# Input in two halves, sums of squares added before the matmul, and experts chosen by ranks

## What was changed

- The input xT and the first half of the first u unit are each loaded in two halves, with a semaphore of their own. The gains of the q and k norms come with the second part of the constants; three small loads on ScalarE's queue go. The first part of the constants has 112 columns fewer.
- The warm-up has five matmuls instead of six. VectorE adds the squares of the eight blocks of columns down to two, TensorE sums two blocks instead of eight, after the first u block. The second u block is also projected from the raw input and scaled on VectorE.
- The wait for the scaled C stands at its first use (outputs of the first two pairs, first turned query on ScalarE), not ahead of the dense steps.
- The group and the two experts are chosen by ranks: how many other logits are larger, or equal with a lower index. The maxima, one-hots and differences for the weights come after the choice, and the rest of the weights after the gathered input is taken. Counting places takes two matmuls in place of three.

```diff
 def sync_of_first_layer(sp):
     sp.dma_start(con[:, 0:NCONST1], A["constants"][:, 0:NCONST1]).then_inc(con_in, 16)
-    sp.dma_start(x_turned, A["xT"]).then_inc(xT_in, 16)
-    sp.dma_start(ring[:, 0, 0:2048], A["front"][0, :, 0:2048]).then_inc(u_half, 16)
+    for n in range(2):
+        sp.dma_start(x_turned[:, 4 * n:4 * n + 4, :], A["xT"][:, 4 * n:4 * n + 4, :]).then_inc(xT_in[n], 16)
+    for n in range(2):
+        sp.dma_start(ring[:, 0, 1024 * n:1024 * n + 1024], A["front"][0, :, 1024 * n:1024 * n + 1024]).then_inc(u_block_in[n], 16)
...
 def scalar_of_first_layer(act):
-    for c, name in enumerate(("q_norm_w", "k_norm_w")):
-        act.dma_start(qkw[:, 3 * c:3 * c + 3, :], A[name][0, :, 0:16].partition_broadcast(P)).then_inc(misc_in, 16)
-    act.dma_start(qk_col, A["qk_columns"]).then_inc(misc_in, 16)
     act.dma_start(posi[:, :], A["att_positions"]).then_inc(misc_in, 16)
...
-    for j in range(1, 4):
+    for j in range(2, 4):
         take_u(j)
...
-    act.wait_ge(c_scaled, 1)
-    act.wait_ge(misc_in, 64)
+    act.wait_ge(con2_in, 16)
...
                 tq.to_read(act, s)
+                if s == 0:
+                    act.wait_ge(c_scaled, 1)
...
 def tensor_of_first_layer(pe):
     pe.wait_ge(con_in, 16)
-    for n in range(6):
+    for n in range(5):
         pe.matmul(banks[7][:, 0:256], ident, con[:, 0:256], start=True, stop=True)
-    for k in range(KD):
-        pe.wait_ge(sq_done, k // 2 + 1)
-        ins = pe.matmul(tp.tile(TP_X)[:, 0:256], C("ones"), squares[:, 256 * k:256 * k + 256], start=(k == 0), stop=(k == KD - 1))
-    tp.filled(ins, TP_X)
+
+    def sum_of_squares():
+        pe.wait_ge(sq_added, 3)
+        for k in range(2):
+            ins = pe.matmul(tp.tile(TP_X)[:, 0:256], C("ones"), squares[:, 256 * k:256 * k + 256], start=(k == 0), stop=(k == 1))
+        tp.filled(ins, TP_X)
...
-            elif s == 1:
+            elif s == 2:
                 pe.wait_ge(hT_ready, k + 1)
-            ins = pe.matmul(pj.tile(s)[:, 0:256], w[:, m, k, :], (hT if s else raw)[:, k, :], ...)
+            ins = pe.matmul(pj.tile(s)[:, 0:256], w[:, m, k, :], (raw if s < 2 else hT)[:, k, :], ...)
...
-    for m in range(4):
+    project_u(0, 0)
+    sum_of_squares()
+    for m in range(1, 4):
         project_u(0, m)
...
-    pe.wait_ge(c_scaled, 1)
     for h in range(STEPS):
...
 def gains_onto_input():
-    dve.wait_ge(xT_in, 16)
     for k in range(KD):
+        dve.wait_ge(xT_in[k // 4], 16)
         dve.tensor_scalar(raw[:, k, :], x_turned[:, k, :], normw[:, k:k + 1], None, ALU.mult).then_inc(raw_ready, 1)
+    for n in range(2):
+        dve.wait_ge(sq_done, 2 * n + 2)
+        a, b = (squares[:, 512 * m:512 * m + 512] for m in (2 * n, 2 * n + 1))
+        dve.tensor_tensor(a, a, b, ALU.add).then_inc(sq_added, 1)
+    dve.wait_ge(sq_added, 2)
+    dve.tensor_tensor(squares[:, 0:512], squares[:, 0:512], squares[:, 1024:1536], ALU.add).then_inc(sq_added, 1)

 def scale_rows():
     tp.after_read(dve, TP_X)
     link(dve, dve.reciprocal(rows1, rows1), rows1_ready)
     dve.wait_ge(raw_ready, KD)
+    scale_u(0)
     for k in range(KD):
         dve.tensor_tensor(hT[:, k, :], raw[:, k, :], rows1, ALU.mult).then_inc(hT_ready, 1)
-    pj.to_read(dve, PJ_U)
-    pj.emptied(dve.tensor_tensor(uT[:, 0, :], pj.tile(PJ_U)[:, 0:256], rows1, ALU.mult), PJ_U)
+    scale_u(1)
...
 def tensor_of_experts(pe):
-    pe.wait_ge(chosen, 1)
+    pe.wait_ge(chosen, 3)
     up, ones = C("upper"), C("ones")
-    pe.matmul(banks[5][:, 0:32], up, aexp[:, 0, :], start=True, stop=True)
-    pe.matmul(banks[5][:, 32:64], up, aexp[:, 1, :], start=True, stop=False)
-    pe.matmul(banks[5][:, 32:64], ones, aexp[:, 0, :], start=False, stop=True).then_inc(places_full, 1)
+    pe.matmul(banks[5][:, 0:64], up, none_and_chosen[:, 32:96], start=True, stop=False)
+    pe.matmul(banks[5][:, 0:64], ones, none_and_chosen[:, 0:64], start=False, stop=True).then_inc(places_full, 1)
...
 def vector_of_experts(dve):
-    def first_largest(onehot, x, largest, rev, n, tmp):
-        step(dve.tensor_tensor(tmp, x, b2(largest, n), ALU.is_equal))
-        step(dve.tensor_tensor(tmp, tmp, bc(rev.unsqueeze(1), [P, 2, n]), ALU.mult))
-        step(dve.tensor_reduce(top, tmp, AX.X, ALU.max))
-        step(dve.tensor_tensor(onehot, tmp, b2(top, n), ALU.is_equal))
+    def ranks(out, x, n, lower, beats):
+        larger, equal = beats[:, :, :, 0], beats[:, :, :, 1]
+        other, own = bc(x.unsqueeze(2), [P, 2, n, n]), bc(x.unsqueeze(3), [P, 2, n, n])
+        mark(dve.tensor_tensor(equal, other, own, ALU.is_equal), dve3)
+        link(dve, dve.tensor_tensor(larger, other, own, ALU.is_gt), dve3)
+        first = bc(lower.rearrange("p (e f) -> p e f", e=n).unsqueeze(1), [P, 2, n, n])
+        step(dve.tensor_tensor(equal, equal, first, ALU.mult))
+        step(dve.tensor_reduce(out, beats.rearrange("p i e v f -> p i e (v f)"), AX.X, ALU.add))
...
-    step(dve.tensor_reduce(gmax, lgg, AX.X, ALU.max))
-    first_largest(goh, lgg, gmax, C("rev4"), 4, gtmp)
+    ranks(grank, lgg, 4, C("lower4"), gbeaten)
+    step(dve.tensor_scalar(goh, grank, 0.0, None, ALU.is_equal))
     step(dve.tensor_tensor(prodg, lge, of_group, ALU.mult))
     step(dve.tensor_reduce(eg, prodg.rearrange("p i g e -> p i e g"), AX.X, ALU.add))
-    step(dve.tensor_reduce(m1, eg, AX.X, ALU.max))
-    first_largest(oh1, eg, m1, C("rev8"), 8, t8)
-    step(dve.scalar_tensor_tensor(out=eg2, in0=oh1, scalar=NEG, in1=eg, op0=ALU.mult, op1=ALU.add))
-    step(dve.tensor_reduce(m2nd, eg2, AX.X, ALU.max))
-    first_largest(oh2, eg2, m2nd, C("rev8"), 8, t8)
-    step(dve.tensor_tensor(s8, oh1, oh2, ALU.add))
-    dve.tensor_tensor(by_group(aexp), bc(s8.unsqueeze(2), [P, 2, 4, 8]), of_group, ALU.mult).then_inc(chosen, 1)
+    ranks(rank, eg, 8, C("lower8"), beaten)
+    for i in range(2):
+        dve.scalar_tensor_tensor(out=by_group(aexp)[:, i], in0=bc(rank[:, i].unsqueeze(1), [P, 4, 8]), scalar=2.0,
+                                 in1=of_group[:, i], op0=ALU.is_lt, op1=ALU.mult).then_inc(chosen, 1)
...
```

More of the change, by code:

```diff
@@ L30 @@
 HALF_PI = math.pi / 2
-CONST_WIDTHS = [("ident", 128), ("ones", 128), ("iota", 128), ("inv_freq", 8), ("halfpi", 1), ("eps", 1),
+CONST_WIDTHS = [("ident", 128), ("ones", 128), ("iota", 16), ("inv_freq", 8), ("halfpi", 1), ("eps", 1),
                 ("folds", 3), ("columns", 16), ("ssm_par", 96), ("norm_mix", 8),
                 ("none", 128), ("causal", 128), ("mask0", 512), ("mask1", 512), ("tri64", 64), ("slots", 32), ("upper", 128),
-                ("chunk0", 256), ("cos2", 64), ("sin2", 64), ("rev4", 4), ("rev8", 8),
+                ("chunk0", 256), ("cos2", 64), ("sin2", 64), ("lower4", 16), ("lower8", 64), ("qk_rows", 96), ("qk_columns", 6),
                 ]
@@ L70, in constants @@
     put("upper", (p <= np.arange(P)[None, :]) - PLACE0 * np.eye(P))
-    put("iota", np.arange(P)[None, :])
+    put("iota", np.arange(16)[None, :])
     put("chunk0", (np.arange(256) % 64 != 0)[None, :])
@@ L81, in constants @@
     put("ones", 1.0)
-    put("rev4", 4.0 - np.arange(4)[None, :])
-    put("rev8", 8.0 - np.arange(8)[None, :])
+    for n in (4, 8):
+        put(f"lower{n}", np.tri(n, n, -1).reshape(1, n * n))
     return c
@@ L189, in qk_columns, with qk_rows @@
     return np.concatenate([gains, gains], 1).T
+def qk_rows(inputs):
+    gains = np.concatenate([inputs["q_norm_w"][0], inputs["k_norm_w"][0]])[:, :16]
+    return np.broadcast_to(gains.reshape(1, 96), (P, 96))
 def column_layout(inputs):
     return np.concatenate([inputs[name][0].reshape(KD, P).T for name in ("norm_w", "d_skip")], 1)
-LAID_OUT = ("positions", "lam_re", "lam_im", "log_dt", "b_re", "b_im", "c_re", "c_im", "norm_w", "d_skip", "norm_mix_2")
+LAID_OUT = ("positions", "q_norm_w", "k_norm_w", "lam_re", "lam_im", "log_dt", "b_re", "b_im", "c_re", "c_im", "norm_w", "d_skip", "norm_mix_2")
 FRONT = ([(f"u{n}", "w_in", W1COLS["u"] + 512 * n, 8) for n in range(2)]
@@ L261, in build @@
         con = sb("con", [P, NCONST])
-        small = sb("small", [P, 1024])
+        small = sb("small", [P, 972])
         psum = stack.enter_context(nc.psum_tensor("psum", [P, 8, 512], F32))
@@ L430, in build @@
         mag_c, ang_c, frac_c = (pst[:, a, :] for a in range(3))
-        qkw = small[:, 148:244].rearrange("p (c n) -> p c n", c=6)
+        qkw = C("qk_rows").rearrange("p (c n) -> p c n", c=6)
         rope_tmp = [small[:, 244:500], small[:, 700:956]]
-        qk_col = small[:, 694:700]
+        qk_col = C("qk_columns")
         rope_by_gain = work[:, 3072:3456].rearrange("p (a c i n) -> p a c i n", a=2, c=6, i=2)
@@ L440, in build @@
         ropcos = small[:, 582:598].rearrange("p (i n) -> p i n", i=2)
-        hss = [small[:, 972 + 16 * n:988 + 16 * n] for n in range(3)]
+        hss = [small[:, 148 + 16 * n:164 + 16 * n] for n in range(3)]
         hrs = [small[:, 646 + 16 * n:662 + 16 * n] for n in range(3)]
@@ L475, in build @@
             last_fill[name] = s
```

(83 more changed lines are left out.)

## The program it belongs to

```python
h = rms_norm(x, norm_w)                      # x * rsqrt(mean(x*x) + eps) * w
u_s, z_s, q, k, v, z_a, r_s, r_a = split(h @ w_in)
y_s = s5_branch(u_s, ...)                    # scan over the states; C is scaled by f = (exp(lam*dt) - 1) / lam
q = apply_partial_rope(rms_norm(q, q_norm_w), positions)
k = apply_partial_rope(rms_norm(k, k_norm_w), positions)
...
g_sel = argmax(xt @ w_rg + b_rg)             # one of 4 groups
e_in_group = the 8 expert logits of that group
top_v, top_i = lax.top_k(e_in_group, 2)      # ties: the lower index first
e_w = softmax(top_v) * max(softmax(g_logits))
out[t] += e_w * (silu(x @ w1[e]) * (x @ w3[e])) @ w2[e]
```

## Where the time went without the edit

| what | value |
|---|---|
| median of three runs | 1091.53 us |
| profiled execution, its own time | 1091.93 us |
| profiled execution, span | 1090.1 us |
| TensorE matmuls busy | 951.0 us, 87% |
| VectorE busy | 407.5 us, 37% |
| ScalarE busy | 257.3 us, 24% |
| GpSimd busy | 157.3 us, 14% |
| data moved by DMA | 292.93 MB, mean 269 GB/s |
| chain that ended last | TensorE 60%, DMA 32%, ScalarE 3%, VectorE 2% |

### Profiler output for the unedited kernel

The page is one execution under the profiler, slowest core; times in us unless marked ns, Lnnn a source line. Parts: engine busy times, 40 slices in busy tenths (PEclk is TensorE's granted clock), DMA queues, the critical chain, the costliest instruction groups (busy, mean ns, idle before and its releaser), DMA issues.

```text
span 1090.1 us, 12714 instructions
## 1 busy us (share of the span) xinstructions
PE 951.0 (87%) x5108; PEld 560.0 (51%) x5108; DVE 407.5 (37%) x701; ACT 257.3 (24%) x629; POOL 157.3 (14%) x107
## 2 busy tenths in 40 slices
PE   8999999999999999999999998966665867676756
PEld 7655645568888857545788753423221313131312
DVE  6779899836621113263633222210110102020201
ACT  3595977423411021312312020000000000000000
POOL 0976777830000000000000000000000000000000
PEclk9999999999999999999999999988887878897988
DMA  9444244242234447643224789999999999999997
GB/s 356 194 154 154 79 155 155 99 176 85 91 141 155 155 155 256 232 153 125 88 98 155 322 339 378 430 427 423 427 427 425 430 427 429 429 426 429 427 429 313
DMA packets 29777, 292.93 MB, mean 269 GB/s; under 512 B 8480, under 2 KB 9376, under 8 KB 10912
## 3 DMA queue, kind: packets, MB, share of 16 engines
q1 hardware_dynamic: 28640, 292.21, 66.1%
q10 hardware_dynamic: 1088, 0.05, 0.1%
HBM read 291.20 MB, written 1.05 MB: 268 GB/s over the span
## 4 chain that ended last, share of the span: by engine, by line
PE 60%; DMA 32%; ACT 3%; DVE 2%; issue 2%; POOL 1%; SPq 0%; DVEq 0%; ACTq 0%; POOLq 0%
DMA mem<-in_experts 32%; PE psum L332 15%; PE psum L339 8%; PE psum L323 8%; PE psum L311 6%; PE psum L316 5%; PE psum L1532 3%; PE psum L784 3%; PE psum L1858 1%; PE psum L1559 1%; PE psum L818 1%; PE psum L881 1%; PE psum L1549 1%; PE psum L869 1%; PE psum L1512 1%
## 5 line engine op out<-in xcount | busy, mean ns | idle before, releaser
L1532 PE MATMUL psum<-mem 128*32 128x512 f32 x1012 | 151.9, 731 | 79.7 <-DMA mem<-in_experts 79.6
L323 PE MATMUL psum<-mem,hT 128*128 128x512 f32 x288 | 126.3, 595 | 0.8 <-ACT mem L629 0.8
L1532 PEld LDWEIGHTS psum<-mem 128*32 128x32 f32 x1012 | 31.6, 122 | 181.6 <-DMA mem<-in_experts 112.0
L332 PE MATMUL psum<-hT,mem 128*128 128x256 f32 x512 | 115.2, 381 | 0.0
L332 PEld LDWEIGHTS psum<-hT,mem 128*128 128x128 f32 x512 | 95.6, 190 | 15.9 <-issue 2.9
L323 PEld LDWEIGHTS psum<-mem,hT 128*128 128x128 f32 x288 | 55.7, 196 | 64.8 <-issue 64.8
L332 PE MATMUL psum<-mem 128*128 128x256 f32 x320 | 69.7, 379 | 0.0
L311 PE MATMUL psum<-mem,hT 128*128 128x512 f32 x160 | 69.2, 592 | 0.0
L1677 DVE SCALAR_TENSOR_TENSOR mem<-mem,psum 128x512 f32<-128x512 f32 x8 | 5.5, 686 | 158.6 <-ACT mem L1429 158.6
L332 PEld LDWEIGHTS psum<-mem 128*128 128x128 f32 x320 | 60.6, 190 | 8.1
L1559 PE MATMUL psum<-mem 128*32 128x512 f32 x256 | 41.2, 777 | 22.9 <-DMA mem<-in_experts 18.7
(11 more groups left out here) (362 smaller groups left out, 1197.3 us busy)
## 6 DMA issues: line engine op xcount, KB each, us to landing
mem<-in_experts SPq DMA_DIRECT2D x86, 2048.0 KB, 35.5
mem<-in_front SPq DMA_DIRECT2D x39, 2048.0 KB, 7.8
mem<-in_experts SPq DMA_DIRECT2D x18, 1024.0 KB, 33.0
mem<-in_front SPq DMA_DIRECT2D x2, 1024.0 KB, 10.3
xn<-in_xT SPq DMA_DIRECT2D x1, 1024.0 KB, 7.1
mem<-in_ssm_b SPq DMA_DIRECT2D x2, 512.0 KB, 12.5
mem<-in_ssm_c SPq DMA_DIRECT2D x2, 512.0 KB, 17.9
xres<-in_x SPq DMA_DIRECT2D x1, 1024.0 KB, 10.0
```

Source lines behind the costliest of these rows:

```text
L323: ins = pe.matmul(dst, tokens[:, k, i], w[:, k, :], start=(k == 0), stop=(k == KD - 1))
L332: ins = pe.matmul(dst[:, at:at + T], w[:, k, P * m:P * m + P], rhs[:, k, :], start=(k == 0), stop=(k == nk - 1))
L1532: ins = pe.matmul(banks[m // 2 % 2][32 * q:32 * q + 32, :], xgT[:, k, 32 * q:32 * q + 32], w[q][:, FF * kk:FF * kk + FF], start=(k == 0), ...
```

## Measured

The kernel needs nearly the same time, 0.38% more.

The changed kernel takes 1094.85 us (median of six runs, 1093.95 to 1098.31) against 1091.31 us before (six runs, 1090.06 to 1091.58): ratio 1.0038, 95% interval 1.0028 to 1.0048. It is slower, by some 3.5 us. The profiled execution took 1093.98 us with a span of 1092.1, so it is one of the faster ones; the profiled execution before, 1091.93 us, is slower than its kernel's median.

The account below looks back on a forecast made before the run. TensorE was taken to bound the kernel up to the router, the experts' weights behind it. Gains of 2.0 us at the start and 1.5 at the router, 3.5 in all, gave 1088.0 us, range 1085.5 to 1091.0.

Parts of the forecast that it names:

- TensorE's lead is cut to about 2 us: Where turned queries need ScalarE: GpSimd's scan pairs and ScalarE's third trigonometric step leave about 2 us of TensorE's lead.
- the forecast's own 9.5 to 10 us: Start: estimated time when the first projection, which began at 13.61 us, would start after waiting for its first weight block.
- TensorE's lead over its old self: Start: TensorE leaves the u projections some 3 us earlier, and 0.4 us more without waiting for C's factor.
- The forecast's strongest way to a slower end: VectorE's set-up and GpSimd's factor 1 us or more late, full DMA queue swallows router's gain: 1092.5 us; slower 0.07.
- the other 1.5 us of the forecast: Router: shorter chain plus 0.3 us from the counting matmuls, about 1.5 us, should reach the stream of experts.
- The chain of small operations: Router, L1612 to L1622: 19 linked steps of 4.28 us become about 12 with ranks, an estimated 3.1 us.
- The gap that the forecast read in the DMA traffic: At 660 to 690 us, 383 GB/s instead of 432: about 3 us waiting for units to be used.

## Looking back

### Why the prediction was wrong

**The main cause.** The change is slower because it hung what VectorE does behind the norm on the first u projection: TensorE sums the squares only after it, and VectorE scales the block it yields ahead of hT. VectorE's reciprocal started at 17.22 us in place of 14.32, GpSimd started to scale C at 31.39 in place of 28.17, the scan pairs came later, and TensorE waited 3.76 us (0.44 before) for the second turn (transpose) of the queries, which began at 115.50 in place of 112.37. Nothing of these 3.13 us was caught up before the experts: from the turn to the end of the router's logits both kernels take 538.86 us. With only VectorE's seven angle operations moved into the 5.15 us in which it now idled, and TensorE's order as in the change, the kernel took 1090.05 us in place of 1094.85, with C at 28.00 and the turn at 111.78. With the sum alone put back ahead of the projection it stayed slow, at 1095.77 us: the reciprocal came at 14.03, but VectorE then waited 3.40 us for the first block of u, and C started at 31.91. In the kernel before, four extra VectorE operations ahead of the same set-up gave 1096.04 us in place of 1090.67. In both kernels and in five variants the turn began 83.8 to 84.2 us behind GpSimd's first operation on C. Only in the kernel with the extra operations was it 85.9: there TensorE itself waits 3.73 us for C ahead of its dense steps, and the granted clock fell behind that wait (0.52 at 46 to 48 us).

**The step that failed** was "TensorE's lead is cut to about 2 us", the forecast's gain at the start. It took VectorE's set-up as not shortened, and so as unmoved. But the prediction itself had put the sum behind a projection that waits for its weights: from the forecast's own 9.5 to 10 us, 3.62 for the projection and 1 for the sum, the sum would have ended at 14.1 to 14.6 in place of 13.78, and the trace has 16.68. Two sizes were missed beside that: the weights let the projection start only at 10.40, and it took 5.41 us, since the granted clock fell to 0.50 behind 2.22 us of idling. With seven warm-up matmuls the projection took 3.72 us. So TensorE's lead over its old self, forecast at some 3 us and 0.4 more ahead of the dense steps, was 0.86 there (its first dense projection began at 42.66 in place of 43.52), and with C 3.22 us late even that could only turn into waiting.

**The forecast's strongest way to a slower end** named this very mechanism (later sum, later factor, TensorE waits), but sized the delay at 1 us or more and the time at 1092.5 us, and gave slower a chance of 0.07. C came 3.2 us late and the turn 3.1 us.

**The router,** the other 1.5 us of the forecast. The chain of small operations was sized well (3.1 us forecast, 3.17 measured, from 4.28). That the gain would reach the experts' stream was wrong for the most part: the first expert matmul waits for a half unit loaded into hT, issued when the logits end and landed 7.68 us later. The time from the logits to that matmul fell by 0.43 us, not 1.5. With the ranks alone on the kernel before it fell by 0.37 us, and the time by 1.4 us with an interval of 0.2 to 2.4. The gap that the forecast read in the DMA traffic (383 GB/s behind 432) was there, but it did not say what the first expert matmul waits for.

**What is left.** The two profiled executions lie 2.05 us apart, the medians 3.54. Of the 1.49 us between, 0.62 are there because the profiled execution before (1091.93 us) was slower than its median, and 0.87 because that of the changed kernel (1093.98) was faster than its own. A clock that falls behind the long wait would lengthen other executions of the change. It was seen in the variant with seven warm-up matmuls (2.0 us more between turn and logits), and filling that variant's wait with discarded work brought its time from 1094.65 to 1092.0 us. For the change itself it is only argued: its profiled execution kept 1.00 there, and the mean clocks of its six executions do not follow their times (0.942 at 1093.95 and at 1095.31 us, 0.938 at 1094.46).

### What to carry to other kernels

Before moving an operation behind another on an in-order engine, follow its result to every engine that waits for it: here TensorE reached its dense projections 0.9 us earlier, and the path over VectorE, GpSimd and ScalarE became 3 us longer. Look for every operation that now hangs on the late one: with the sum alone put back the kernel gained nothing (1095.77 us), since VectorE met the same projection one step later. Where an engine is left idle at such a place, work that needs nothing new belongs into the gap; with seven operations moved there the kernel took 4.8 us less than the change, of which the trace shows 3.7 at the turn. A chain of small operations is worth shortening only down to the next thing that its successor waits for, so look for the load that lands second.

### What the runs showed of the hardware

- A wait of TensorE can cost more than its length, but not in each execution. Behind 3.78 us of idling the granted clock fell to 0.50 (1.2 GHz) in the variant with seven warm-ups, and the work up to the logits took 2.0 us more; behind 3.76 us in the profiled execution of the change it stayed at 1.00. Up to 125 us the traces of both kernels and of all variants have nine waits of TensorE over 1 us, if the wait for the constants at each start is left out. Behind six it fell to 0.50 (1.90, 2.22, 2.24, 3.53, 3.73 and 3.78 us), behind three it stayed at 1.00 (1.33, 1.78 and 3.76 us): length alone did not decide. The Trainium skill's page "TensorE: Matmul & The Clock Gate", section "HAM oscillation — how this bites in real kernels", says that TensorE's waits for data can throttle its clock, so that the work behind them starts slow; these traces agree for six of the nine waits.
- Useless work made the kernel faster: 3.71 us of discarded matmuls in a wait that had to be waited anyway took it from 1094.65 to 1092.0 us (1.9 us less, each against its own runs of the kernel before).
- The clock also fell with TensorE busy: at 654 to 656 us it was 0.50 in the variant with seven warm-ups, where transposes and narrow matmuls (36 columns) for the logits had run just before, and the eight router warm-ups took 4.89 us in place of 3.70. With the sum moved ahead it was 0.50 at 656 to 658 us, and they took 5.08. In the profiled execution of the change the same work kept 1.00.
